# First attention's loop on one core: query projections cut in two halves, with transpositions and scores between them

## The chip, the cores and the metric

The kernel runs on one core of a Trainium2 chip. The metric is the device time of one execution in microseconds (us). Engines are named as in the profile: PE is the matmul engine (TensorE), PEld its weight loads, DVE is VectorE, ACT is ScalarE, POOL is GpSimd and SP is SyncE, which issues nearly all transfers.

## The reference

A model of two layers on 256 tokens of 1024 features. Layer 0 mixes with a sparse attention of 16 heads that share one key and one value head; layer 1 with a dilated attention. After each mixer stands an expert layer: 64 experts with 8 chosen for a token, and a shared one. The part that the change touches, cut to what matters:

```python
q, k, v, qi, ki, wi = jnp.split(x @ w_in, ...)      # q: 16 heads of 128; k, v: one head
# idx: the 64 best keys of each query, by an index score
logits = jnp.einsum('bthe,btke->bhtk', q_b, k_g) * A_HEAD_DIM ** -0.5
logits = logits + t5_bias(rel_bias, ...)             # a bias by distance and head
p = jax.nn.softmax(logits, axis=-1)
o = jnp.einsum('bhtk,btke->bthe', p, v_g)
return o.reshape(bsz, seq, A_Q) @ w_o                # output projection
```

All is float32. The kernel keeps its precision in the projections by splitting each operand in an upper part and a rest, both of type fp32r, and by adding three products: upper by upper, upper by rest, rest by upper.

## The kernel before, in words

A prelude computes the index scores, the chosen keys (as a mask `sel` over all keys), the keys `kT`, the values `v_a` and the queries of step 0. Then `attention_phase` runs the heads in 8 passes (`STEPS`) of two heads each. It is written out by hand: each engine has its own list of instructions, and semaphores tie them together. Nothing reorders work; an instruction that waits holds all behind it on its engine.

For step j and head c (0 or 1) the chain is: the query projection `a_project` (24 matmuls: 3 products times 8 blocks of 128 features), its evacuation by ACT into `q_a`, the scores (`logits`, two blocks of rows), on DVE the bias and the maximum, on ACT the exponentials, on DVE the normalising, on PE three transpositions (`trans`), on ACT the copy into `pT`, on PE the product with the values (`pv`), and after both heads ACT's copy of the output into `oT`. In pass j, PE projects the queries of step j + 1 and finishes the heads of step j. The query weights of step j + 2 are loaded as 1 MB into `raw`, split by ACT into `wq_hi` (`a_upper`) and by DVE into `raw_low` (`a_lower`), in two buffers that alternate.

SP issues the loads in one queue: `a_pair` waits until the projections of step j - 2 are done (`pr_done`), loads the query weights of step j, and then two tiles of bias. After the pairs for steps 2 and 3 come the first four output weights (`wo`, 1 MB each), then the pairs for steps 4 to 7, and after the last projection six units of the experts' weights. POOL adds the mask to the bias tiles. After the loop, the output projection takes eight units of weights; ACT splits each unit and the outputs that go with it (`out_upper`), DVE makes the rests.

Of the kernel before, what the change touches and what calls it, by code (L numbers as in the profile page):

```python
# [16 lines left out]
P = 128  # L17
# [28 lines left out]
def build(nc, t, out):  # L46

    with ExitStack() as ctx:
# [115 lines left out]
        def attention_phase(sem, old, tag, G, scale, pieces, project, load_first, load_loop, load_after, bias_ready, bias_of,  # L164
                      q_of, k_of, v_of, evac_piece, o_step, o_chunks, wo_view, wo_units, ar, far,
                      upper, lower, upper_at, lower_at, first_lowers, second_logits, w_hi_at, w_hi_size,
                      extra_pool=None, first_done=False):
# [39 lines left out]
            def loop(eng, stage):  # L207

                for j in range(STEPS):
                    stage(j, j % 2, j // 2)  # L210

            def split(eng, part, table, at, j, b, half):

                for ahead, i in table.get(at, ()):
                    if not (isinstance(j, int) and j + ahead >= STEPS):
                        part(eng, j + ahead, (b + ahead) % 2, half + (b + ahead) // 2, i)

            with nc.Block() as block:
# [20 lines left out]
                def _(pe):  # L239
                    def piece(j, b, half, i):  # L240
                        wait(pe, pr_free, PP * j + i - 1)
                        project(pe, j, b, half, i).then_inc(pr_done, 1)

                    def logits(j, b, c):
                        r = 2 * j + c
                        pe.wait_ge(pr_free, PP * j + PP)
                        wait(pe, stt_done, r - 1 if G == 1 else r)
                        for g in range(G):
                            bank = psum[:, 2 + (c if G == 1 else g), :]
                            for a in range(TC):  # L250
                                last = pe.matmul(bank[:, a * P:a * P + P * (a + 1)], q_of(b, c, g, a), k_of(b, c, g, a),
                                                 start=True, stop=True)
                        last.then_inc(qk_done, 1)
# [21 lines left out]
                    def stage(j, b, half):  # L275

                        more = not (isinstance(j, int) and j == STEPS - 1)
                        for c in range(2):
                            r = 2 * j + c
                            for i in range(c * PP // 2, (c + 1) * PP // 2):  # L280
                                if i == second_logits:
                                    logits(j, b, 1)
# [1360 lines left out]
        def a_project(pe, j, b, half, i, bank=0):  # L1643
            if i == 0:
                pe.wait_ge(wq_lower, j + 1)
# [357 lines left out]
```

## Time and profile before

| What | Time, us |
|---|---|
| median of 3 runs (1585.72 to 1587.0) | 1585.97 |
| the profiled execution | 1587.38 |
| its span in the profile | 1585.7 |
| passes 0 to 7 and the tail of the loop | 61.48 to 152.08 |
| output projection | 152.08 to 199.63 |
| first experts begin | about 240 |

Times in the profile are counted from the start of the span. A pass is counted here from the first matmul of its query projection; pass 7 has none, and is counted from the end of pass 6. The granted clock is the share of PE's full 2.4 GHz.

### The profile page before, as it was taken

The numbers are of one execution on the slowest core, as the hardware profiler recorded it, in microseconds if no ns is written. First come the engines' busy times: TensorE is split into PE (matmuls) and PEld (weight loads), VectorE is DVE, ScalarE is ACT, GpSimd is POOL, SyncE is SP. The second block draws the span as 40 slices with busy tenths as digits, with TensorE's granted clock in tenths as the row PEclk, the third lists the DMA queues.
The fourth block names the chain that finished last, engine by engine and source line by source line (L and its number), as shares of the span: only waits on it lengthen the run. The fifth ranks groups of instructions, "written<-read, shape, count | busy, mean of one in ns | idle before, by whom it ended". The sixth has DMA issues, their size and how long they took to land. (4 is left out here: it accounts for less than half of the span.)

```text
span 1585.7 us, 21102 instructions
## 1 busy us (share of the span) xinstructions
PE 1507.2 (95%) x8724; PEld 935.1 (59%) x8724; DVE 517.9 (33%) x873; ACT 449.0 (28%) x881; POOL 16.0 (1%) x21
## 2 busy tenths in 40 slices
PE   8888969999999999997999999999999999999995
PEld 6776845454454554544899999864554544545542
DVE  2655461111121121114645565562121211211214
ACT  3344322112121121115454455431121121211211
POOL 0110000000000000000000000000000000000000
PEclk9998979999999999998999999999999999999998
DMA  6355385999999999995577765376999999999980
GB/s 231 93 197 196 106 356 219 404 416 422 419 418 417 421 420 418 415 403 148 217 209 165 184 183 126 136 314 253 392 421 421 420 416 420 417 417 419 421 367 27
DMA packets 85904, 494.16 MB, mean 312 GB/s; under 512 B 9292, under 2 KB 26252, under 8 KB 31277
## 3 DMA queue, kind: packets, MB, share of 16 engines
q1 hardware_dynamic: 85804, 492.75, 80.3%
q8 instruction: 73, 1.20, 0.3%
q14 instruction: 27, 0.21, 0.0%
HBM read 491.57 MB, written 1.15 MB: 311 GB/s over the span
## 5 line engine op out<-in xcount | busy, mean ns | idle before, releaser
L1499 PE MATMUL psum<-ring,m_X 128*64 128x512 f32 x2048 | 452.2, 594 | 0.0
L1499 PEld LDWEIGHTS psum<-ring,m_X 128*64 128x64 f32 x2048 | 141.7, 137 | 255.8 <-issue 255.8
L1519 PE MATMUL psum<-ring,m_s_s_hid 128*64 128x512 f32 x1024 | 230.7, 592 | 1.0 <-issue 1.0
L1389 DVE SCALAR_TENSOR_TENSOR m_s_s_act<-m_s_s_sig,m_s_slot_gate,psum 128x256 f32<-128x256 f32 x64 | 30.8, 481 | 465.0 <-ACT m_s_s_sig L1312 465.0
L1519 PEld LDWEIGHTS psum<-ring,m_s_s_hid 128*64 128x64 f32 x1024 | 73.8, 137 | 146.1 <-issue 146.1
L1399 DVE TENSOR_TENSOR m_s_y_lo<-psum,m_s_y_hi 128x512 fp32r<-128x512 f32 x128 | 88.6, 692 | 159.8 <-ACT m_s_y_hi L1331 159.8
L1312 ACT ACTIVATE m_s_s_sig<-psum 128x256 f32<-128x256 f32 x64 | 24.5, 383 | 393.6 <-PE psum L1499 393.6
L1331 ACT ACTIVATE m_s_y_hi<-psum 128x512 fp32r<-128x512 f32 x128 | 76.5, 597 | 156.9 <-PE psum L1519 156.9
L1470 PE MATMUL psum<-m_s_pick,xh 128*128 128x256 f32 x512 | 103.9, 284 | 6.9 <-DVE m_s_pick L1379 6.9
L1527 PE MATMUL psum<-m_s_y_hi,m_s_pickT 128*128 128x512 f32 x256 | 108.3, 423 | 1.7 <-DVE m_s_y_lo L1399 1.7
L1470 PE MATMUL psum<-m_s_pick,xl 128*128 128x256 f32 x512 | 103.6, 284 | 0.0
L1527 PE MATMUL psum<-m_s_y_lo,m_s_pickT 128*128 128x512 f32 x256 | 100.8, 394 | 0.0
L1470 PEld LDWEIGHTS psum<-m_s_pick,xh 128*128 128x128 f32 x512 | 88.2, 192 | 18.6 <-DVE m_s_pick L1379 8.6
L1374 DVE COPY m_X<-psum 128x512 f32<-128x512 f32 x64 | 44.3, 692 | 163.7 <-PE psum L1470 163.7
L1906 DVE TENSOR_TENSOR raw_low<-raw,b_w_hi 128x3072 fp32r<-128x3072 f32 x24 | 80.4, 3352 | 47.6 <-ACT b_w_hi L1901 47.6
L1527 PEld LDWEIGHTS psum<-m_s_y_hi,m_s_pickT 128*128 128x128 f32 x256 | 48.0, 187 | 61.9 <-DVE m_s_y_lo L1399 56.3
L1470 PEld LDWEIGHTS psum<-m_s_pick,xl 128*128 128x128 f32 x512 | 79.8, 192 | 0.0
L1901 ACT ACTIVATE b_w_hi<-raw 128x3072 fp32r<-128x3072 f32 x24 | 66.5, 2769 | 11.8 <-DMA raw<-in_b_w_in_parts 11.8
L1305 ACT ACTIVATE m_s_pickT<-psum 128x256 fp32r<-128x256 f32 x64 | 24.7, 386 | 143.7 <-PE psum L1482 143.7
L1299 ACT ACTIVATE m_X<-psum 128x512 f32<-128x512 f32 x64 | 38.2, 597 | 91.2 <-PE psum L1470 91.2
L522 PE MATMUL psum<-xTh,b_w_hi 128*128 128x256 f32 x384 | 56.1, 289 | 0.0
L522 PE MATMUL psum<-xTh,raw_low 128*128 128x256 f32 x384 | 53.2, 281 | 0.0
(248 smaller groups left out, 1695.9 us busy)
## 6 DMA issues: line engine op xcount, KB each, us to landing
ring<-in_moe_w_gate SPq DMA_DIRECT2D x128, 1024.0 KB, 12.3
ring<-in_moe_w_up SPq DMA_DIRECT2D x128, 1024.0 KB, 14.3
ring<-in_moe_w_down SPq DMA_DIRECT2D x128, 1024.0 KB, 8.6
raw<-in_b_w_in_parts SPq DMA_DIRECT2D x24, 1536.0 KB, 7.7
raw<-in_a_w_q SPq DMA_DIRECT2D x8, 1024.0 KB, 5.1
a_wo<-in_a_w_o SPq DMA_DIRECT2D x8, 1024.0 KB, 7.5
b_bias<-bias_lines SPq DMA_DIRECT2D x16, 384.0 KB, 9.6
b_wo<-in_b_w_o SPq DMA_DIRECT2D x4, 1024.0 KB, 12.7
```

What stands on the lines that cost most here:

```text
L522: last = pe.matmul(psum[:, i % 2, 0:SEQ], wk[:, k, (i % 3) * P:(i % 3) * P + P], x[:, k, :], **flags)
L1299: act.activation(X[:, qb, 2 * r:2 * r + 2, :, :].rearrange("p k c s -> p (k c s)"), R0, ACT.Copy)\
L1331: act.activation(yh[:, m, :], psum[:, 6 + m, :], ACT.Copy).then_inc(sm["yhi"], 1)
L1374: dve.tensor_copy(X[:, qb, 2 * r:2 * r + 2, :, :].rearrange("p k c s -> p (k c s)"), R1).then_inc(sm["x_dve"], 1)
L1389: dve.scalar_tensor_tensor(out=av[:, :], in0=sig[:, :], scalar=gsl[:, p.b:p.b + 1], in1=psum[:, 4 + p.b, D_EXPERT:], op0=ALU.mult, op1=ALU ...
L1399: dve.tensor_tensor(yl[:, m, :], psum[:, 6 + m, :], yh[:, m, :].bitcast(F32), ALU.subtract)\
L1470: last = pe.matmul(psum[:, 6 + r % 2, kk * 4 * SLOTS:(kk + 1) * 4 * SLOTS], x[:, a, 2 * r + kk, :], pick[:, qb, a, :], start=(s == 0 and a ...
L1499: last = pe.matmul(psum[half(x), 4 + p.b, :].rearrange("p (i f) -> p i f", i=2), X[:, p.qb, k, 2 * p.b + x, :], ring[:, at:at + 2, k * D_E ...
L1519: last = pe.matmul(psum[half(x), 6 + m, :], hid[:, j, half(x)], down_weights(p.slot, x, j, m), start=(j == 0), stop=(j == 1))
L1527: last = pe.matmul(psum[:, 2 * a + m, :], pickT[:, p.b, a * P:a * P + P], y[:, m, :], start=False, stop=(final and s == 1), skip_group_che ...
L1901: act.activation(wb_hi[:, i, :], raw_flat[:, s, :], ACT.Copy).then_inc(wb_upper[i], 1)
L1906: dve.tensor_tensor(raw_low_flat[:, s, :], raw_flat[:, s, :], wb_hi[:, i, :].bitcast(F32), ALU.subtract).then_inc(wb_lower[i], 1)
```

## The change

The loop over passes is written anew for this attention alone.

- PE: each projection of 24 matmuls is cut in two halves of 12. In pass j the order is: first half for head 0 of step j + 1, transpositions of head 0, second half, product of head 0; first half for head 1, scores of step j + 1's head 0, transpositions of head 1, second half, product of head 1, scores of step j + 1's head 1. The scores of step 0's two heads both stand ahead of the loop.
- ACT: the copy into `pT` for head 0, exponentials of head 1, evacuation of head 0's projection, both half splits of the query weights, copy for head 1, evacuation for head 1, exponentials of the next step's head 0, and the copy of the output.
- DVE: the part up to the maximum (`chain`) and the normalising are separate functions; the next step's chain for head 0 stands between the two halves of the rest split.
- The splits `a_upper` and `a_lower` work on halves of 1024 columns, so there are 16 of each where there were 8. The projection waits for both halves. The first two steps' splits stand in the prelude, also as halves.
- In the last pass, ACT splits the first output weights after head 1's exponentials, not before them.
- SP's and POOL's lists stay as they are.

On PE, one pass in the middle of the loop. L1649 and L1647 are the projection, L261 and L250 the transpositions, L271, L272 and L260, L261 the product with the values, L251 and L240 the scores. Before:

```order
L1649 MATMUL psum<-xTh,a_wq_hi 128x256 x8
L1649 MATMUL psum<-xTl,a_wq_hi 128x256 x8
L1649 MATMUL psum<-xTh,raw_low 128x256 x8
L261 MATMUL psum<-ident,a_prob 128x128 x3
L271 MATMUL psum<-a_pT,a_v 128x256
L272 MATMUL psum<-a_pT,a_v 128x128
L1649 MATMUL psum<-xTh,a_wq_hi 128x256 x8
L1649 MATMUL psum<-xTl,a_wq_hi 128x256 x8
L1649 MATMUL psum<-xTh,raw_low 128x256 x8
L261 MATMUL psum<-ident,a_prob 128x128 x3
L251 MATMUL psum<-a_kT,a_q 128x128
L251 MATMUL psum<-a_kT,a_q 128x256
```

The same engine and place now:

```order
L1647 MATMUL psum<-xTh,a_wq_hi 128x256 x8
L1647 MATMUL psum<-xTl,a_wq_hi 128x256 x4
L250 MATMUL psum<-ident,a_prob 128x128 x3
L1647 MATMUL psum<-xTl,a_wq_hi 128x256 x4
L1647 MATMUL psum<-xTh,raw_low 128x256 x8
L260 MATMUL psum<-a_pT,a_v 128x256
L261 MATMUL psum<-a_pT,a_v 128x128
L1647 MATMUL psum<-xTh,a_wq_hi 128x256 x8
L1647 MATMUL psum<-xTl,a_wq_hi 128x256 x4
L240 MATMUL psum<-a_kT,a_q 128x128
L240 MATMUL psum<-a_kT,a_q 128x256
L250 MATMUL psum<-ident,a_prob 128x128 x3
```

Twelve matmuls now stand between the transpositions and the product that needs their copy, and the scores of head 0 have moved into the second projection.

On ACT, one pass in which query weights are split. L328 and L310 are exponentials, L1854 and L1855 the evacuation, L341 and L317 the copy into `pT`, L1637 and L1633 the split, L350 and L339 the copy of the output. Before:

```order
L328 ACTIVATE a_prob,a_ssum<-a_scores,a_nmax 128x128
L328 ACTIVATE a_prob,a_ssum<-a_scores,a_nmax 128x256
L1854 ACTIVATE a_q<-psum 128x256
L341 ACTIVATE a_pT<-psum 128x384
L1637 ACTIVATE a_wq_hi<-raw 128x2048
L328 ACTIVATE a_prob,a_ssum<-a_scores,a_nmax 128x128
L328 ACTIVATE a_prob,a_ssum<-a_scores,a_nmax 128x256
L1854 ACTIVATE a_q<-psum 128x256
L341 ACTIVATE a_pT<-psum 128x384
L350 ACTIVATE a_oT<-psum 128x512
```

Now, from the copy for head 0 on:

```order
L317 ACTIVATE a_pT<-psum 128x384
L310 ACTIVATE a_prob,a_ssum<-a_scores,a_nmax 128x128
L310 ACTIVATE a_prob,a_ssum<-a_scores,a_nmax 128x256
L1855 ACTIVATE a_q<-psum 128x256
L1633 ACTIVATE a_wq_hi<-raw 128x1024 x2
L317 ACTIVATE a_pT<-psum 128x384
L1855 ACTIVATE a_q<-psum 128x256
L310 ACTIVATE a_prob,a_ssum<-a_scores,a_nmax 128x128
L310 ACTIVATE a_prob,a_ssum<-a_scores,a_nmax 128x256
L339 ACTIVATE a_oT<-psum 128x512
```

The split has moved from between the two heads' exponentials to behind both the exponentials and the evacuation, and ahead of head 1's copy.

On DVE, the same passes. L392 and L377 are the reciprocal, L395 and L380 the normalising, L383 and L365 the bias, L387 and L369 the maximum, L390 and L372 its sign, L1641 and L1637 the rests. Before, from head 1's chain on:

```order
L383 SCALAR_TENSOR_TENSOR a_scores<-psum,a_bias_sel 128x384
L387 TENSOR_REDUCE a_smax<-a_scores 128x1 x2
L390 TENSOR_SCALAR a_nmax<-a_smax 128x2
L392 RECIPROCAL a_sinv<-a_ssum 128x2
L395 TENSOR_SCALAR a_prob<-a_prob,a_sinv 128x128
L395 TENSOR_SCALAR a_prob<-a_prob,a_sinv 128x256
L1641 TENSOR_TENSOR raw_low<-raw,a_wq_hi 128x2048
```

Now, from head 1's normalising on:

```order
L377 RECIPROCAL a_sinv<-a_ssum 128x2
L380 TENSOR_SCALAR a_prob<-a_prob,a_sinv 128x128
L380 TENSOR_SCALAR a_prob<-a_prob,a_sinv 128x256
L1637 TENSOR_TENSOR raw_low<-raw,a_wq_hi 128x1024
L365 SCALAR_TENSOR_TENSOR a_scores<-psum,a_bias_sel 128x384
L369 TENSOR_REDUCE a_smax<-a_scores 128x1 x2
L372 TENSOR_SCALAR a_nmax<-a_smax 128x2
L1637 TENSOR_TENSOR raw_low<-raw,a_wq_hi 128x1024
```

The next step's chain stands between the halves of the rest. The core of the diff, without what the rows show:

```diff
+                    chain(0, 0)
+                    for j in range(STEPS):
+                        normalise(j, 0)
+                        chain(j, 1)
+                        normalise(j, 1)
+                        if j + 2 < STEPS:
+                            lower(dve, j + 2, 0)
+                        if j + 1 < STEPS:
+                            chain(j + 1, 0)
+                        if j + 2 < STEPS:
+                            lower(dve, j + 2, 1)
...
+                        else:
+                            out_upper(0)
...
-            if i == 0:
-                pe.wait_ge(wq_lower, j + 1)
+            if half == 0 and i == 0:
+                pe.wait_ge(wq_lower, 2 * j + 2)
```

## Rows read from the trace of the kernel before

**Rows 1.** Passes 0, 2, 4, 7: length, engines' busy us, PEclk, DMA, GB/s.

```profile
61.48:73.22 11.74, 9.71 (x72) 8.83 (x71) 7.21 (x17) 5.50 (x14) 4.59 (x5) 1.00 0.47 140
...
83.45:99.87 16.42, 11.10 (x72) 10.19 (x71) 6.88 (x18) 6.20 (x16) 1.95 (x2) 0.90 0.79 282
...
110.08:120.31 10.23, 9.50 (x73) 8.82 (x71) 6.13 (x16) 5.84 (x15) 1.97 (x2) 1.00 0.46 137
...
140.76:152.08 11.32, 5.10 (x17) 3.16 (x15) 5.99 (x15) 6.13 (x15) 0.00 (x0) 0.65 1.01 423
```

**Rows 2.** Waits of SP's queue, 100 to 700: total us, times, longest.

```profile
SPq L1146 <- PE psum L1519: 349.8, 29, 12.4
```

**Rows 3.** Timeline of pass 4: start, us, what; in brackets idle before.

```profile
110.08 1.30 PE L1649 MATMUL psum<-xTh,a_wq_hi 128*128 128x256 f32 x8
...
111.22 1.11 PE L1649 MATMUL psum<-xTl,a_wq_hi 128*128 128x256 f32 x8
...
111.94 0.17 DVE L392 RECIPROCAL a_sinv<-a_ssum 128x2 f32<-128x2 f32 x1 [1.05 <-ACT a_prob L328]
...
112.60 0.55 DVE L383 SCALAR_TENSOR_TENSOR a_scores<-psum,a_bias_sel 128x384 f32<-128x384 f32 x1
...
113.12 0.49 PE L261 MATMUL psum<-ident,a_prob 128*128 128x128 f32 x3
...
113.38 0.38 ACT L1854 ACTIVATE a_q<-psum 128x256 f32<-128x256 f32 x1 [1.47 <-PE psum L1649]
...
113.83 0.17 DVE L390 TENSOR_SCALAR a_nmax<-a_smax 128x2 f32<-128x2 f32 x1
...
114.19 0.70 PE L271 MATMUL psum<-a_pT,a_v 128*128 128x256 f32 x2 [0.58 <-ACT a_pT L341]
...
114.87 1.19 PE L1649 MATMUL psum<-xTh,a_wq_hi 128*128 128x256 f32 x8
...
117.79 0.49 PE L261 MATMUL psum<-ident,a_prob 128*128 128x128 f32 x3
...
118.43 0.92 PE L251 MATMUL psum<-a_kT,a_q 128*128 128x128 f32 x4
```

**Rows 4.** Timeline of pass 0.

```profile
65.98 0.55 PE L261 MATMUL psum<-ident,a_prob 128*128 128x128 f32 x3 [1.30 <-DVE a_prob L395]
...
70.90 0.35 SPq L1632 DMA_DIRECT2D raw<-in_a_w_q  x1
...
72.28 2.53 SPq L223 DMA_DIRECT2D a_wo<-in_a_w_o  x4
```

**Rows 5.** Timeline from the end of pass 1 into pass 2.

```profile
81.12 0.34 SPq L1632 DMA_DIRECT2D raw<-in_a_w_q  x1
...
92.42 1.91 ACT L1637 ACTIVATE a_wq_hi<-raw 128x2048 fp32r<-128x2048 f32 x1 [4.93 <-DMA raw<-in_a_w_q]
...
96.05 0.65 PE L261 MATMUL psum<-ident,a_prob 128*128 128x128 f32 x3 [4.74 <-DVE a_prob L395]
...
97.77 1.06 PE L271 MATMUL psum<-a_pT,a_v 128*128 128x256 f32 x2
```

**Rows 6.** Timeline of pass 7.

```profile
143.16 0.55 PE L261 MATMUL psum<-ident,a_prob 128*128 128x128 f32 x3 [2.05 <-DVE a_prob L395]
...
144.13 1.90 ACT L357 ACTIVATE a_wo_up<-a_wo 128x2048 fp32r<-128x2048 f32 x1
...
148.12 2.28 DVE L403 TENSOR_TENSOR a_wo_low<-a_wo,a_wo_up 128x2048 fp32r<-128x2048 f32 x1
...
150.32 0.69 DVE L406 TENSOR_TENSOR a_oT_low<-a_oT,a_oT_up 128x512 fp32r<-128x512 f32 x1
```

**Rows 7.** Two stretches at a low granted clock (PEclk).

```profile
96.50:99.50 3.00, 3.00 (x12) 2.64 (x12) 2.93 (x5) 0.69 (x2) 0.00 (x0) 0.50 0.21 53
...
144.50:157.50 13.00, 9.41 (x24) 6.90 (x25) 6.41 (x7) 6.33 (x10) 0.00 (x0) 0.50 0.80 338
```

**Rows 8.** DMA issues, 107 to 117: size, us to landing.

```profile
raw<-in_a_w_q SPq DMA_DIRECT2D x1, 1024.0 KB, 4.9
```

More of the change, by code:

```diff
@@ L205, in attention_phase @@
             SL, ST, OT = psum[:, 2:5, :], psum[:, 5:7, :], psum[:, 7, :]
[L207 to L216, printed above, removed]
             with nc.Block() as block:
@@ L239, in _, with piece, logits @@
                 def _(pe):
[L240 to L244, printed above, removed]
-                        r = 2 * j + c
[L246 to L252, printed above, removed]
+                    def piece(j, i, half):
+                        if half == 0:
+                            wait(pe, pr_free, PP * j + i - 1)
+                        last = project(pe, j, i, half)
+                        if half == 1:
+                            last.then_inc(pr_done, 1)
+                    def logits(j, c):
+                        r = 2 * j + c
+                        pe.wait_ge(pr_free, PP * j + c + 1)
+                        wait(pe, stt_done, r - 1)
+                        for a in range(TC):
+                            last = pe.matmul(psum[:, 2 + c, a * P:a * P + P * (a + 1)], q_of(j % 2, c, 0, a), k_of(j % 2, c, 0, a),
+                                             start=True, stop=True)
                         last.then_inc(qk_done, 1)
@@ new lines, in evac, with exps @@
+                        evac_piece(act, j % 2, i).then_inc(pr_free, 1)
+                    def exps(j, c):
+                        r = 2 * j + c
+                        act.wait_ge(max_done, r + 1)
+                        wait(act, tr_done, r - 1)
+                        for a in range(TC):
+                            act.activation(prob[:, c, :, a * P:a * P + P * (a + 1)], S[:, c, :, a * P:a * P + P * (a + 1)],
+                                           ACT.Exp, bias=nmax[:, c, a:a + 1], accum_out=ssum[:, c, a:a + 1]).then_inc(ex_done, 1)
@@ new lines, in turned, with stage @@
+                    def turned(j, c):
+                        r = 2 * j + c
+                        act.wait_ge(tr_done, r + 1)
+                        wait(act, pv_done, r - 1)
+                        act.activation(pT[:, c, :], ST[:, c, 0:LINE], ACT.Copy).then_inc(pt_ev, 1)
+                    def stage(j):
+                        more = j < STEPS - 1
+                        turned(j, 0)
+                        exps(j, 1)
+                        if more:
+                            evac(j + 1, 0)
+                        else:
+                            out_upper(0)
+                        if j + 2 < STEPS:
+                            for x in range(2):
+                                upper(act, j + 2, x)
+                        turned(j, 1)
+                        if more:
+                            evac(j + 1, 1)
+                            exps(j + 1, 0)
+                        act.wait_ge(pv_done, 2 * (j + 1))
```

172 lines of the change are left out of this document (69 added, 103 removed).

## The prediction

> **What bounds the kernel now.** I read the table of stretches first, to place the first attention's loop in the span. Pass 0 starts at 61.48 us, pass 7 ends at 152.08, where the output projection starts; passes 3 to 6 last 10.2 us each, and in them PE is busy 9.5 of 10.2 us [rows 1]. Two passes stand out: pass 2 with 16.42 us, and pass 7 with 11.32 us and PE busy for 5.10 of them [rows 1]. Then I asked whether time won here reaches the end. From the loop's end on, each stage waits for the one before it. In the experts SP's loads wait for PE, 349.8 us in 29 waits [rows 2], and the waits of that stretch name none of PE for a load. So I let a gain in the loop shift all that follows by the same amount.
>
> The timeline of pass 4 shows what a pass consists of [rows 3]. PE does 24 projection matmuls (110.08 to 113.12), a transposition, the product with v from 114.19, 24 more matmuls, a transposition at 117.79, scores at 118.43, and then the second product and the second scores. Between the transposition at 113.12 and the product at 114.19 it waits 0.58 us for ScalarE's copy of the transposed probabilities. The reader is to see that PE sets the pass, with two short holes in it, while DVE and ACT have room: 6.1 and 5.8 of 10.2 us in such a pass.
>
> In pass 2 it is a transfer: the weights for step 4 were issued at 81.12 and ScalarE began to split them at 92.42, after 4.93 us of waiting; an undisturbed load lands in 4.9 us [rows 5, 8]. Four 1 MB loads of output weights, issued at 72.28, stand ahead of it in SP's queue [rows 4].
>
> **The change part by part.** The sum is made against the profiled execution, 1587.38 us with a span of 1585.7; it lies 1.41 above the median of the runs, 1585.97, and I carry the difference over to the median.
>
> Passes 3 to 6, the holes. A transposition alone takes some 0.45 us (its row says 0.49 with its modelled tail), so the first hole is 114.19 - 113.12 - 0.45 = 0.62 and the second 118.43 - 117.79 - 0.45 = 0.19 us [rows 3]. In the new order 12 matmuls (12 x 0.119 = 1.43 us; 16 of them lie between 111.22 and 113.12) lie behind each transposition, longer than the copy that ended the hole; and the scores of the next step's first head come after half a projection, so the evacuation they need is old. Both holes go, 0.81 us. Against that a pass has two more changes from one kind of matmul to another. A run of 8 after scores takes 111.22 - 110.08 = 1.14 us [rows 3] against 8 x 0.119 = 0.95 within a run, so a change costs at most 0.19 and at least nothing; I take 0.1 each, since no more than one of the new changes follows scores. Gain 0.81 - 0.2 = 0.6 a pass, 4 x 0.6 = 2.4 us; bounds 0.43 and 0.81, or 1.7 and 3.2. The Trainium skill (TensorE: Matmul & The Clock Gate, Part 2, the step on LDWEIGHTS) says that the next weights are loaded while the present matmul runs. By it a change would cost nothing, the four passes would give 3.2 us and the sum below would be -4.2; the row with 1.14 says that here it does cost.
>
> What is late next there? I followed a pass of 9.6 us from its first matmul (0). PE: half, transposition at 1.6, half, product at 3.6, half from 4.3, scores 5.7, transposition 6.4, half, product 8.4, scores 9.0. DVE's chain takes 1.4 (112.60 to 114.00), exponentials 1.05, normalising 0.66 [rows 3]. The exponentials of head 0 end at 0.4 and its normalising at 1.1: 0.5 us ahead of the transposition. The copy ends at 2.6, head 1's exponentials at 3.7, the evacuation at 4.1. Then the two half splits: 256 columns take ScalarE 0.38 and 2048 take 1.91 [rows 3, 5], so 1024 take about 1.03, and the halves 2.05 instead of 1.91; on DVE 512 take 0.69 and 2048 take 2.28 [rows 6], so a half takes 1.22. First half split by 5.1, its rest by 6.4, chain of the next head to 8.0, second rest by 9.2, 0.4 ahead of the next pass. So these splits cost nothing, with 0.4 us of cover. The weights are issued about 1.0 us before the pass starts and land 4.9 us later [rows 8], at 3.9; they are wanted at 4.1. That cover is thinnest.
>
> Pass 0. The softmax of the first head decides when its transposition may start, 65.98 [rows 4], and nothing in the change makes that earlier. PE used to fill that time with 24 matmuls and wait 1.30 us; now it has 12 (done at 61.48 + 1.14 + 0.48 = 63.1) and waits 2.88. Afterwards it has to do, before the projections of step 1 are complete, what it did before less the 0.62 hole, plus 12 matmuls with their change (1.5), a set of scores (0.6: the two products and two scores of a pass share what transpositions, runs and holes leave of 10.23) and a transposition (0.45): 2.0 us later. This is where SP waits: the load for step 3 (70.90) and behind it, in the same queue, the four output loads and step 4's weights. I expect that whole queue to move by the 2.0 us. (POOL's adding of the bias follows loads of the same queue, but is wanted a pass later.) Whether the clock falls in the wait of 2.88 is unknown: after 1.30 it stayed at 1.00 in this pass [rows 1]; after 2.05 us in pass 7 the stretch from 144.5 ran at 0.50, that is 1.2 of 2.4 GHz, and after 4.74 in pass 2 the one from 96.5 to 99.5 [rows 5 to 7]. 2.88 is above the 2.05, but in pass 7 more waits stood close by, and here matmuls follow without a break; I hold a fall for twice as likely as none. A fall would make some 3.1 us of matmul time at half speed, 1.5 us lost; bounds 0 and 1.7. I take 1.5, so the queue is 3.5 us late.
>
> Pass 2. The load for step 4 still lands late, at 92.42 + 3.5. Before, 7.45 us passed from there to the first matmul of pass 3 (99.87). Now: half split 1.03, its rest 1.22, chain 1.4, second rest 1.22, handovers 0.15, 5.05 us: 2.4 less. Behind ScalarE's wait stand its copy for head 1, an evacuation and the next exponentials, so PE waits for that copy before step 2's second product; it resumes 2.5 us after the landing, and at 0.50 needs 99.87 - 97.77 = 2.1 us [rows 5] for product and scores, done by 4.6. That wait is about as long as the 4.74 us before, so the clock falls as it did, and may still be low when pass 3 starts: 0.5 us, bounds 0 and 1.7. In sum -1.9.
>
> Pass 7 has no projection. Before, ScalarE split output weights (144.13, 1.90, and the outputs after it) between the copy for head 0 and the exponentials of head 1, and the output projection began 11.32 us after the pass did. Now head 0 is normalised at 1.0 in the pass, head 1's chain ends at 2.4, its exponentials at 3.45, the two splits (2.3) at 5.8; DVE's rests of 2.28 and 0.69 [rows 6] end at 8.4, and the product of head 1 at half clock with its evacuation at 8.7. 11.3 - 8.7 = 2.6 gained; at 9.6 it is 1.7, at 8.4 it is 2.9.
>
> The split weights ahead of the loop (four half conversions instead of two, on ScalarE and DVE) lie under other engines' waits in the prelude; 0, or 0.2 without that cover. Nothing else of the kernel changes.
>
> Sum: +3.5 (pass 0) - 1.9 - 2.4 - 2.6 = -3.4 us. 1587.38 - 3.4 = 1584.0 for an execution like the profiled one, 1585.97 - 3.4 = 1582.6 against the median.
>
> **The rivals.**
> (a) The clock survives pass 0. For it: 1.30 us did no harm. Against it: 2.05 us did. Then 1.5 us less is lost: -4.9, 1581.1.
> (b) The loads pace passes 4 and 5. A pass then lasts landing + 4.1 us, and decides above 5.5 us of landing. For it: 0.2 us of cover. Against it: 4.9 measured. At 6.0 us two passes lose 0.5 each: -2.4, 1583.6.
> (c) Slower: the clock that falls in pass 2 does not come back with pass 3. In pass 7 it stayed at 0.50 over the 13.0 us from 144.5 to 157.5 [rows 7]; with 13.65 us of matmuls at half speed, 6.8 us are lost in place of the 0.5: +2.9, 1588.9. It decides from some 7.8 us of slow matmuls on. Against it: after the present wait in pass 2 it came back within the 4 us to pass 3, with PE as busy as it will be.
> (d) The order isn't what limits, or what is won is absorbed further on (the experts' stream of weights): 0, 1586.0. Against it: SP waits for PE there, not PE for the loads.
>
> **How the numbers follow.** Chances: forecast 0.53, (a) 0.25, (b) 0.10, (c) 0.06, (d) 0.06. A measurement of this kernel tells about 0.2%, 3.2 us, from no change. The forecast lies on that edge, so half of it counts as faster (0.27), nearly all of (a) (0.23), and a little of (b) (0.03): 0.53. Slower by as much is only half of (c) and a little unknown: 0.04. The rest, 0.43, is within. Range: best ends, +2.0 - 2.4 - 3.2 - 2.9 = -6.5, 1579.5; the worst, +3.7 - 0.7 - 1.7 - 1.7 = -0.4, 1585.6. It covers (a) and (b) and leaves (c) and (d) out.
>
> **What would show it.** In the new trace: passes 3 to 6 at 9.6 us without a wait between transposition and product; PE waiting 2.9 us in pass 0 and a granted clock of 0.50 behind it (or 1.00: rival a); the load for step 3 issued 2 to 3.5 us later; ScalarE waiting for step 4's weights, with pass 3 5 us behind their landing; the output projection 8.7 us after pass 7 starts. I am wrong if the queue doesn't move with pass 0, if a pass stays above 10 us, or if the experts' part changes its length.

## The result, and the profile after

The changed kernel took 1578.18 us (median of 4 runs, 1574.64 to 1579.81) beside 1586.49 us of the kernel before: ratio 0.9943, 95% interval 0.9929 to 0.9956, that is 8.3 us less. The forecast was 3.4 us less, 1582.6, with a range from 1579.5 to 1585.6: the direction was right, and the gain more than twice the forecast. A second measurement (below) gave 1580.17, ratio 0.9958 (0.9946 to 0.9969), 6.5 us less. The profiled execution took 1579.81 us, its span is 1578.1 instead of 1585.7.

Passes 0, 2, 5 and 7 after, in the view of [rows 1] (length, busy us of PE, PEld, DVE, ACT, POOL, granted clock, DMA share, GB/s):

```profile
64.72:76.03 11.31, 10.16 (x73) 9.28 (x71) 8.92 (x21) 6.55 (x19) 3.49 (x4) 0.95 0.41 117
85.25:101.83 16.58, 10.81 (x72) 9.59 (x71) 7.20 (x18) 6.09 (x16) 2.94 (x2) 0.84 0.86 326
120.96:130.13 9.17, 9.17 (x70) 8.70 (x71) 6.47 (x16) 5.67 (x16) 2.18 (x2) 1.00 0.48 147
138.97:147.50 8.53, 4.10 (x17) 2.51 (x15) 5.57 (x12) 5.63 (x13) 0.00 (x0) 0.82 0.99 385
```

Pass 5 lasts 9.17 us and the view shows PE busy for all of it, where the 10.23 of [rows 1] had 0.7 us of gaps; the ends of matmuls are modelled, though, and the next view shows that PE waits at the end of this pass. Passes 3, 4 and 6 last 9.66, 9.47 and 8.84 us. (Pass 7 is counted from 0.47 us after the start of the last scores, as it was before.) Pass 2 is as long as ever, pass 7 shorter by 2.8 us. The timeline of pass 5 answers to [rows 3]:

```profile
120.96 1.19 PE L1647 MATMUL psum<-xTh,a_wq_hi 128*128 128x256 f32 x8
121.99 0.64 PE L1647 MATMUL psum<-xTl,a_wq_hi 128*128 128x256 f32 x4
...
122.47 0.49 PE L250 MATMUL psum<-ident,a_prob 128*128 128x128 f32 x3
122.71 0.72 PE L1647 MATMUL psum<-xTl,a_wq_hi 128*128 128x256 f32 x4
...
123.27 1.11 PE L1647 MATMUL psum<-xTh,raw_low 128*128 128x256 f32 x8
...
124.22 0.59 PE L260 MATMUL psum<-a_pT,a_v 128*128 128x256 f32 x2
...
125.78 1.22 DVE L1637 TENSOR_TENSOR raw_low<-raw,a_wq_hi 128x1024 fp32r<-128x1024 f32 x1 [0.65 <-ACT a_wq_hi L1633]
...
126.29 0.82 PE L240 MATMUL psum<-a_kT,a_q 128*128 128x128 f32 x4
126.65 2.18 POOL L1831 TENSOR_TENSOR a_bias_sel<-a_bias,a_sel 128x384 f32<-128x384 f32 x2 [6.99 <-DMA a_bias<-bias_lines]
...
126.94 0.49 PE L250 MATMUL psum<-ident,a_prob 128*128 128x128 f32 x3
127.19 0.72 PE L1647 MATMUL psum<-xTl,a_wq_hi 128*128 128x256 f32 x4
...
128.44 0.42 DVE L372 TENSOR_SCALAR a_nmax<-a_smax 128x2 f32<-128x2 f32 x1
...
128.77 1.21 DVE L1637 TENSOR_TENSOR raw_low<-raw,a_wq_hi 128x1024 fp32r<-128x1024 f32 x1
...
130.10 0.30 PEld L1647 LDWEIGHTS psum<-xTh,a_wq_hi 128*128 128x128 f32 x2 [0.25 <-issue]
```

Three things matter here. No wait stands in front of the product at 124.22. PE goes on 0.25 us after a transposition starts (122.47 to 122.71, 126.94 to 127.19), where I had taken 0.45 for it. And the next pass waits for DVE's second rest: that ends at 129.98, the weight loads of the next projection start 0.12 us later, after 0.25 us of idling, and PE at 130.13. In pass 4 they idle for 0.45 us.

The start of the loop, pass 0 and the change to pass 3, which answer to [rows 4, 5]; before them the row of the kernel before from which its loop is counted:

```profile
60.29 0.89 PE L251 MATMUL psum<-a_kT,a_q 128*128 128x128 f32 x4 [1.24 <-ACTq L362]
```

```profile
62.45 2.84 PE L240 MATMUL psum<-a_kT,a_q 128*128 128x128 f32 x8 [2.76 <-ACTq L350]
...
68.12 0.55 PE L250 MATMUL psum<-ident,a_prob 128*128 128x128 f32 x3 [1.09 <-DVE a_prob L380]
...
74.60 0.35 SPq L1625 DMA_DIRECT2D raw<-in_a_w_q  x1
...
96.11 2.00 ACT L1633 ACTIVATE a_wq_hi<-raw 128x1024 fp32r<-128x1024 f32 x2 [7.03 <-DMA raw<-in_a_w_q]
...
97.16 2.94 POOL L1831 TENSOR_TENSOR a_bias_sel<-a_bias,a_sel 128x384 f32<-128x384 f32 x2 [13.21 <-DMA a_bias<-bias_lines]
97.20 2.04 DVE L1637 TENSOR_TENSOR raw_low<-raw,a_wq_hi 128x1024 fp32r<-128x1024 f32 x1 [7.78 <-ACT a_wq_hi L1633]
...
98.54 1.22 PE L260 MATMUL psum<-a_pT,a_v 128*128 128x256 f32 x2 [5.41 <-ACT a_pT L317]
...
101.83 1.92 PE L1647 MATMUL psum<-xTh,a_wq_hi 128*128 128x256 f32 x8 [0.36 <-DVE raw_low L1637]
```

The loop began 2.2 us later than in the profile of before, in a prelude whose order of work is the same (only its four splits are halved): the granted clock was at 0.50 over another stretch of it. Of the twelve experiments seven began their loop between 59.6 and 60.3 us, one at 60.6 and four between 62.5 and 63.0, and the new prelude ends at either; the two profiles with the old one ended at 60.3 and 59.6, which doesn't tell whether it also ends late. From the first scores to the weights of step 4 it took 33.66 us (before 92.42 - 60.29 = 32.13), and from there to pass 3 5.72 (before 7.45). In pass 7, which answers to [rows 6], the transposition no longer waits 2.05 us, and the split of the output weights stands behind the exponentials:

```profile
140.14 0.55 PE L250 MATMUL psum<-ident,a_prob 128*128 128x128 f32 x3 [0.73 <-DVE a_prob L380]
...
142.33 1.89 ACT L346 ACTIVATE a_wo_up<-a_wo 128x2048 fp32r<-128x2048 f32 x1
...
145.17 1.22 PE L260 MATMUL psum<-a_pT,a_v 128*128 128x256 f32 x2 [1.36 <-ACT a_pT L317]
...
147.50 0.79 PE L293 MATMUL psum<-a_wo_up,a_oT_up 128*128 128x512 f32 x1 [0.69 <-ACT a_oT L339]
```

The loop, from the first scores to the output projection, takes 85.05 us instead of 91.79: 6.7 less. Outside it the two profiles differ by +2.2 (prelude), -1.8 (from the output projection to the first experts), and -1.2 in all that follows; with the loop that makes the 7.6 us between the spans.

### The profile page after: what moved, and what is told of

It reads as the page before. It is cut to its first block and busy times, and to the rows that moved or that the text cites. A ratio compares the mean times of both kernels' runs of the same rounds, so it can differ in the third digit from the quotient of the medians.

```text
span 1578.1 us, 21112 instructions
## 1 busy us (share of the span) xinstructions
PE 1504.1 (95%) x8724; PEld 933.8 (59%) x8724; DVE 521.9 (33%) x881; ACT 449.3 (28%) x889; POOL 18.2 (1%) x21
```

## The experiments

Single executions of a kernel differ by up to 6 us, while the loop of the changed kernel came out within 0.1 us in its two profiles. So the loop's own length and the length of pass 5 are given from each trace (one execution each), beside the times. All ratios are against the kernel before, whose medians beside them lay between 1586.3 and 1586.7.

| Kernel | loop, us | pass 5, us | median, us | ratio (95%) |
|---|---|---|---|---|
| before | 91.79 | 10.22 | 1586.49 | 1 |
| changed | 85.05 | 9.17 | 1578.18 | 0.9943 (0.9929 to 0.9956) |
| changed, again | 85.16 | 9.17 | 1580.17 | 0.9958 (0.9946 to 0.9969) |
| PE's order back | 93.34 | 11.51 | 1585.94 | 0.9999 (0.9988 to 1.0009) |
| ACT's and DVE's order back | 103.20 | 12.45 | 1600.11 | 1.0082 (1.0064 to 1.0101) |
| last pass's order back | 87.16 | 9.17 | 1581.56 | 0.9974 (0.9961 to 0.9986) |
| pass 0 with a whole projection | 84.95 | 9.21 | 1579.29 | 0.9954 (0.9938 to 0.9971) |
| splits undivided | 88.08 | 10.00 | 1581.77 | 0.9973 (0.9963 to 0.9983) |
| POOL's addition late | 87.64 | 9.66 | 1581.10 | 0.9961 (0.9946 to 0.9975) |
| head 1 whole | 90.58 | 10.66 | 1582.92 | 0.9980 (0.9970 to 0.9991) |
| head 0 whole | 89.00 | 10.94 | 1582.75 | 0.9983 (0.9974 to 0.9993) |
| before, output loads spread | 86.43 | 10.23 | 1580.56 | 0.9964 (0.9953 to 0.9975) |
| changed, output loads spread | 78.59 | 9.17 | 1572.21 | 0.9911 (0.9898 to 0.9924) |
| the same, pass 0 whole | 77.98 | 9.41 | 1570.44 | 0.9907 (0.9890 to 0.9924) |

**Which half of the change shortens a pass?** Two kernels each undo one half. The first puts PE's order back:

```diff
                         for c in range(2):
                             if more:
                                 piece(j + 1, c, 0)
-                                if c == 1:
-                                    logits(j + 1, 0)
+                                piece(j + 1, c, 1)
                             trans(2 * j + c, c, 0)
-                            if more:
-                                piece(j + 1, c, 1)
+                            if c == 1 and more:
+                                logits(j + 1, 0)
                             pv(2 * j + c, j, j % 2, c, 0)
```

> Only TensorE's order in the loop goes back: each projection whole (24 matmuls) ahead of the transposition, the next step's first scores behind the second transposition; ScalarE and VectorE keep the new order. Theory (the holes behind the transpositions were 0.8 and 0.4 us long, and the halves fill them): passes 3 to 6 go from some 9.2 to 10.2 us, four times +1.0; pass 0 needs 12 matmuls less behind its transposition, so the load for step 3 and all behind it come 1.5 us earlier; pass 7 stays at 8.4. Loop 85.1 + 4.0 - 1.5 = 87.6 us, time about 1580.7. Rival 1 (the holes are 0.6 us a pass as I had predicted, and the rest is the clock's doing): passes at 9.7 to 9.8, loop 85.9. Rival 2 (the new order on ScalarE and VectorE shortens the pass): passes stay near 9.2, loop 83.6.

The second puts the order of ACT and DVE back; the splits stay halved:

```diff
-                        turned(j, 0)
-                        exps(j, 1)
+                        exps(j, 0)
                         if more:
                             evac(j + 1, 0)
+                        turned(j, 0)
...
-                        normalise(j, 0)
-                        chain(j, 1)
-                        normalise(j, 1)
+                        for c in range(2):
+                            chain(j, c)
+                            normalise(j, c)
```

> TensorE keeps the halves, ScalarE and VectorE go back to the order of the kernel before (exponentials, evacuation, copy for each head; splits behind head 0's copy; in the last pass the output split ahead of head 1's exponentials). Theory: the evacuation then stands ahead of the copy on ScalarE, and it needs the second half of the projection, so the copy no longer runs beside that half: a hole of about 1 us (0.4 evacuation, 0.5 copy, handovers) in front of each product, passes 3 to 6 at 10.6 to 11.2 us, pass 7 at 11.3, loop at or above that of the kernel before (91.8), time 1586 or more. Rival (the halves on TensorE alone bring the gain of the passes): passes at 9.2 to 9.6, loop 88 to 89.

Both passes are longer than the 10.2 us of the kernel before: 11.51 with ACT's and DVE's new order alone, 12.45 with PE's new order alone, 9.17 with both. All three guesses for the first kernel were wrong: the hole comes back, and a longer wait with it, at the pass's start, for DVE's rest of the query weights. Its timeline in pass 4 (1.27 us in front of the pass, 0.58 in front of the product):

```profile
111.08 1.19 PE L1646 MATMUL psum<-xTh,a_wq_hi 128*128 128x256 f32 x8 [1.27 <-DVE raw_low L1636]
...
114.00 0.49 PE L250 MATMUL psum<-ident,a_prob 128*128 128x128 f32 x3
...
115.08 0.70 PE L260 MATMUL psum<-a_pT,a_v 128*128 128x256 f32 x2 [0.58 <-ACT a_pT L316]
```

The second did what was expected of it, and more: the evacuation (122.49) stands between PE's second half and the copy, and PE waits 0.85 us for the copy in front of each product. Its timeline in pass 4:

```profile
122.49 0.38 ACT L1850 ACTIVATE a_q<-psum 128x256 f32<-128x256 f32 x1 [2.84 <-PE psum L1642]
...
122.77 0.48 ACT L317 ACTIVATE a_pT<-psum 128x384 f32<-128x384 f32 x1
...
123.30 0.70 PE L260 MATMUL psum<-a_pT,a_v 128*128 128x256 f32 x2 [0.85 <-ACT a_pT L317]
...
126.84 0.55 PE L250 MATMUL psum<-ident,a_prob 128*128 128x128 f32 x3 [0.54 <-DVE a_prob L379]
```

So neither half of the change is a gain by itself; the price of one is paid by the other.

**Which of PE's two halves?** To find where the 1.27 us come from, each head alone gets its whole projection back.

```diff
                             if more:
                                 piece(j + 1, c, 0)
-                                if c == 1:
-                                    logits(j + 1, 0)
+                                if c == 1:
+                                    piece(j + 1, c, 1)
                             trans(2 * j + c, c, 0)
                             if more:
-                                piece(j + 1, c, 1)
+                                if c == 0:
+                                    piece(j + 1, c, 1)
+                                else:
+                                    logits(j + 1, 0)
```

> One edit against the changed kernel, on TensorE: head 1's projection stands whole ahead of head 1's transposition, and the next step's first scores behind it, as before the change; head 0 keeps its halves. Theory (each hole by itself: from a transposition's start to the next instruction 0.25 us, so the one of head 1 was 118.43 - 117.79 - 0.25 = 0.39 us, and a half behind it costs 0.08): passes 4 to 6 go from 9.2 to 9.5 us, unless ScalarE's later copy for head 1 makes the next pass wait; loop 85.1 + 7 x 0.3 at most, about 86.5. Rival (only the pair of halves works, as with both projections whole, 11.5 us): passes at 10 or more, loop 90.

The rival was right: 10.66 us. The timeline of pass 4 shows why, and it isn't the hole:

```profile
117.71 0.82 PE L240 MATMUL psum<-a_kT,a_q 128*128 128x128 f32 x4
...
118.63 0.56 DVE L368 SCALAR_TENSOR_TENSOR a_scores<-psum,a_bias_sel 128x384 f32<-128x384 f32 x1 [1.93 <-issue]
...
119.94 1.22 DVE L1640 TENSOR_TENSOR raw_low<-raw,a_wq_hi 128x1024 fp32r<-128x1024 f32 x1
```

The scores come 7.07 us after the pass's start (110.64), not 5.33. DVE, whose list has the next step's chain between its two rests, stands idle for 1.93 us, its second rest ends late, and PE waits 1.27 us for that at the start of the next pass, as long as with both projections whole. Head 0 alone:

```diff
                                 if c == 1:
                                     logits(j + 1, 0)
+                                else:
+                                    piece(j + 1, c, 1)
                             trans(2 * j + c, c, 0)
-                            if more:
+                            if more and c == 1:
                                 piece(j + 1, c, 1)
```

> One edit against the changed kernel, on TensorE: head 0's projection stands whole ahead of head 0's transposition, head 1 keeps its halves. Theory: the hole in front of head 0's product comes back, 0.8 us; but ScalarE's list begins its pass with the copy for head 0, so head 1's exponentials, the evacuation, both splits and VectorE's second rest come 1.5 us later as well, and the next pass waits for that rest: passes at 11.2 to 11.5 us as with both projections whole, loop about 93. Rival (the hole alone): passes at 10.0, loop 89 to 90.

Here both things that the theory names appear, the hole (0.58 us for the copy) and the wait for DVE's rest, in the timeline of pass 5. The second was smaller than forecast, 0.81 us at the ends of passes 4 and 5; pass 3 ended without it and was 9.87 us long, and the loop came out at 89.0, where the rival had it.

```profile
119.94 1.19 PE L1649 MATMUL psum<-xTh,a_wq_hi 128*128 128x256 f32 x8 [0.81 <-DVE raw_low L1639]
...
123.93 0.70 PE L260 MATMUL psum<-a_pT,a_v 128*128 128x256 f32 x2 [0.58 <-ACT a_pT L319]
```

**The halves of the splits.** The splits in the loop are whole again:

```diff
-                            for x in range(2):
-                                upper(act, j + 2, x)
+                            upper(act, j + 2, 2)
...
-                            lower(dve, j + 2, 0)
+                            lower(dve, j + 2, 2)
                         if j + 1 < STEPS:
                             chain(j + 1, 0)
-                        if j + 2 < STEPS:
-                            lower(dve, j + 2, 1)
```

> One edit against the changed kernel: the splits of the query weights in the loop are whole again (2048 columns on ScalarE, then 2048 on VectorE, the next step's chain behind them). Theory: the chain of the next step's head 0 ends some 1.3 us later in each pass with a split (0 to 5), by more than the 0.4 us of cover that I had reckoned; the next pass's first transposition waits, and passes 3 to 5 go from 9.2 to about 9.9 us, pass 6 to 9.9 and pass 7 unchanged; loop about 88, time 1581. Rival (the cover is large enough): passes stay at 9.2, loop 85.

As the theory had it: loop 88.08, passes 10.0 to 10.5 us, with PE waiting for the next head's normalising (1.07 us in pass 6), because the next step's chain (131.40) stands behind the whole rest:

```profile
128.79 2.69 DVE L1634 TENSOR_TENSOR raw_low<-raw,a_wq_hi 128x2048 fp32r<-128x2048 f32 x1 [1.39 <-ACT a_wq_hi L1630]
...
131.40 0.55 DVE L364 SCALAR_TENSOR_TENSOR a_scores<-psum,a_bias_sel 128x384 f32<-128x384 f32 x1
...
134.65 0.55 PE L250 MATMUL psum<-ident,a_prob 128*128 128x128 f32 x3 [1.07 <-DVE a_prob L379]
```

**Pass 7.**

```diff
                         turned(j, 0)
+                        if not more:
+                            out_upper(0)
                         exps(j, 1)
                         if more:
                             evac(j + 1, 0)
-                        else:
-                            out_upper(0)
```

> One edit against the changed kernel: in the last pass the split of the first output weights stands ahead of head 1's exponentials again. Theory: all of pass 7's gain is this order; the pass goes from 8.4 to 10.7 to 11.4 us (split 1.9 and the outputs after it 0.4, and what the low clock adds), all else as it was, loop 87.4 to 88.1, time about 1580.9. Rival (the pass gained because the chain of head 0 came earlier): it stays below 9.5, loop below 86.3.

Neither: pass 7 takes 9.97 us (137.21 to 147.18). The order of the output split is worth 9.97 - 8.53 = 1.4 us. The other 11.32 - 9.97 = 1.35 fit head 0's exponentials, which now stand at the end of ACT's list for the pass before: the first wait of pass 7 is 0.73 us here too, where [rows 6] have 2.05, 1.32 more. This execution began its loop at 60.02 us at full clock, and shows what the forecast for pass 0 had described, a long wait and a low clock behind it (timeline, then the stretch from 66.0 to 68.0):

```profile
65.70 0.90 PE L250 MATMUL psum<-ident,a_prob 128*128 128x128 f32 x3 [2.72 <-DVE a_prob L380]
...
73.45 0.34 SPq L1625 DMA_DIRECT2D raw<-in_a_w_q  x1
...
94.14 2.00 ACT L1633 ACTIVATE a_wq_hi<-raw 128x1024 fp32r<-128x1024 f32 x2 [6.65 <-DMA raw<-in_a_w_q]
...
95.23 1.23 DVE L1637 TENSOR_TENSOR raw_low<-raw,a_wq_hi 128x1024 fp32r<-128x1024 f32 x1 [7.38 <-ACT a_wq_hi L1633]
95.35 2.92 POOL L1831 TENSOR_TENSOR a_bias_sel<-a_bias,a_sel 128x384 f32<-128x384 f32 x2 [10.98 <-DMA a_bias<-bias_lines]
```

```profile
66.00:68.00 2.00, 2.00 (x11) 2.00 (x10) 0.90 (x4) 1.36 (x5) 0.00 (x0) 0.50 0.35 50
```

**Pass 0.**

```diff
+                            if j == 0 and c == 0:
+                                piece(1, 0, 1)
                             trans(2 * j + c, c, 0)
-                            if more:
+                            if more and (j or c):
                                 piece(j + 1, c, 1)
```

> One edit against the changed kernel: in pass 0 the first projection stands whole ahead of the first transposition, halves only from there on. Theory: the transposition waits for the softmax anyway, so 12 matmuls less lie behind it; the load for step 3, the four output loads and the load for step 4 come 1.5 us earlier, and with them pass 3; loop 83.6, time 1576.7. If the clock is low when pass 0 starts, the 24 matmuls outlast the softmax and the gain shrinks towards 0. Rival (the landing for step 4 is not tied to the issue for step 3): loop stays at 85.1, and only the stretch of pass 0 changes.

The condition came true: the clock was low at the loop's start (62.94), the 24 matmuls lasted at least as long as the softmax (no wait in front of the transposition), and the load for step 3 was issued 74.68 - 62.94 = 11.74 us after the loop began, 0.4 earlier than in the changed kernel (12.15). Loop 84.95. What pass 0 costs at full clock this run can't say.

**The changed kernel again.**

> The changed kernel once more, in more runs beside the kernel before on one chip. Theory (loop -6.7 us; what the first traces show besides lies outside the changed part and comes from where the clock happens to fall): prelude at 60.1 or 62.6 us by chance, loop 85 to 87 us, output projection to first experts 85.3 to 87.2 us in both kernels alike, time 6 to 8 us below the kernel before. Rival (the change also shortens what follows the loop): the stretch from the output projection to the first experts stays 1.5 us or more below the 87.2 us of the kernel before in every run, time 8 us or more below.

The loop is 85.16 us and the time 6.5 us below, as the theory had them. But the stretch from the output projection to the first experts takes 85.6 us, 1.6 less than the 87.2 of the kernel before, which is the rival's mark; its 8 us or more were not reached. In the other traces that stretch is 87.2 to 87.3 us in the three kernels with ACT's and DVE's old order, and 85.1 to 85.8 in ten of the eleven with the new one (86.8 in the other). In the profile of before the granted clock is still 0.50 at 157.5, 5.4 us into the output projection [rows 7]; in that of after the low stretch ends soon after 151.0, less than 4 us into it:

```profile
145.00:151.00 6.00, 5.14 (x12) 3.99 (x13) 3.86 (x3) 3.03 (x4) 0.00 (x0) 0.50 1.01 426
```

A second low stretch stands ahead of the first experts: 0.50 from 202.3 to 219.1 us in the profile of before, from 199.1 to 212.6 in that of after. In the kernel with 86.8 us (output loads spread, below) it is as long as before, 188.3 to 205.2. So part of the gain lies behind the loop, as less time at the low clock, and it goes with the order of ACT and DVE, even where the loop is no shorter: with PE's order back the loop is 1.5 us longer than before and the time the same. Why the order shortens these stretches was not tried.

**The wait in pass 2.** Pass 2 stayed at 16 us. The output loads are taken out of its way: one behind each of the pairs for steps 4 to 7.

```diff
                     load_first(sp, pr_done)
-                    for u in range(4):
-                        sp.dma_start(wo[:, u, :, :], wo_view(u)).then_inc(wo_in[u], 16)
-                    load_loop(sp, pr_done, stt_done)
+                    def load_out(u):
+                        sp.dma_start(wo[:, u, :, :], wo_view(u)).then_inc(wo_in[u], 16)
+                    load_loop(sp, pr_done, load_out)
...
             for j in range(4, STEPS):
                 a_pair(sp, pr_done, j, j % 2)
+                load_out(j - 4)
```

> One edit against the changed kernel, in SP's list alone: the first four output loads (1 MB each) stand behind the pairs for steps 4, 5, 6 and 7, one each, and no longer all ahead of the pair for step 4. Theory (the output loads, and nothing else, make pass 2 long): the load for step 4 lands 5 us after its issue, ScalarE no longer waits 7 us for it, the clock doesn't fall there, pass 2 lasts 9.2 to 9.5 us in place of 16.6; loop about 77.8, time about 1571. Rival 1 (the loads only move the wait: the pair behind each output load then lands late): passes 4 to 6 grow by 1 us or more each, loop 80 to 82. Rival 2 (what is won is lost again in the output projection, which waits for its weights): loop 78, but the stretch behind it 5 us longer, time 1576 or more.

Pass 2 (83.59 to 93.29) takes 9.70 us at full clock, and ACT begins to split the weights of step 4 without a wait, 5.0 us after their issue:

```profile
82.55 0.35 SPq L1625 DMA_DIRECT2D raw<-in_a_w_q  x1
...
83.93 0.69 SPq L211 DMA_DIRECT2D a_wo<-in_a_w_o  x1
87.53 2.01 ACT L1633 ACTIVATE a_wq_hi<-raw 128x1024 fp32r<-128x1024 f32 x2
```

```profile
83.59:93.29 9.70, 9.36 (x73) 8.76 (x71) 7.26 (x18) 6.58 (x18) 2.68 (x3) 1.00 0.87 264
```

The loop takes 78.59 us and the kernel 1572.21, 0.9911 of before; this beats both kernels. The same edit on the kernel before:

> The kernel before with the output loads spread in SP's list, one behind each pair for steps 4 to 7. Theory (the output loads make pass 2 long in the kernel before too): pass 2 goes from 16.4 to 10.2 us, loop 91.8 - 6.2 = 85.6, time about 1580; the whole change is then worth 85.6 - 78.6 = 7 us on top of it, as it is without. Rival (in the kernel before the transfer hides other waits): pass 2 stays above 12 us, loop 88 or more.

Its time is 1580.56: by itself the order of the loads is worth 5.9 us, nearly as much as the whole change. With it in both kernels the loops differ by 86.43 - 78.59 = 7.8 us, without it by 6.7. So the two gains add up, and the change is worth rather more (1.1 us in these single profiles) without the wait in pass 2 that it leaves in place. With pass 0's edit on top:

> The changed kernel with the output loads spread and pass 0's first projection whole ahead of its transposition. Theory: with no transfer in pass 2, pass 0 counts in full: 12 matmuls less behind the first transposition, 1.2 to 1.5 us; where the prelude ends at 60 us and the clock falls in pass 0, the wait there shrinks from 2.7 to 1.3 us and the fall may stay away. Loop 76.5 to 78 in place of 78.6, time 1570 to 1572. Where the prelude ends at 62.6, the slow 24 matmuls outlast the softmax and nothing is won. Rival (pass 0 is limited by something later, the second scores or the evacuation): loop 78.6.

Loop 77.98, time 1570.44, ratio 0.9907 (0.9890 to 0.9924) beside 0.9911 (0.9898 to 0.9924): the two can't be told apart. In the profiled execution the clock was again low during the first scores (0.50 from 60.3 to 63.6 us), and nothing was waited for in front of the first transposition, so this run doesn't price pass 0 at full clock either.

**DVE and POOL.** In pass 2 of the changed kernel a half rest took 2.04 us where I had reckoned 1.22.

```diff
                 if not first:
                     pool.wait_ge(stt_done, 2 * j - 2)
+                    pool.wait_ge(wq_lower, 2 * j + 2)
```

> One edit against the changed kernel: from step 2 on GpSimd adds the mask to the bias of a step only after VectorE has made both rests of that step's query weights. Theory (VectorE's rest took 2.04 us in pass 2, not 1.22, because GpSimd's addition had begun just before it): the rest takes 1.22 us there, GpSimd's two additions 1.95 in place of 2.94, pass 3 starts 5.4 us after step 4's weights are there and not 5.7, loop 0.3 us shorter. Rival (the memory is slowed by the landing loads): the rest takes 2 us again.

The rest takes 1.23 us, POOL's additions 1.96, and pass 3 starts 100.25 - 95.34 = 4.9 us after the landing, not 5.7. But the loop is longer, 87.64 us: POOL's addition now runs into the next head's normalising, which takes 1.64 us instead of 0.55, and PE waits 0.41 us for it in passes 1, 2, 4, 5 and 6:

```profile
110.79 1.96 POOL L1832 TENSOR_TENSOR a_bias_sel<-a_bias,a_sel 128x384 f32<-128x384 f32 x2 [8.56 <-DVE raw_low L1637]
...
111.26 1.64 DVE L380 TENSOR_SCALAR a_prob<-a_prob,a_sinv 128x128 f32<-128x128 f32 x2
...
112.96 0.33 PE L250 MATMUL psum<-ident,a_prob 128*128 128x128 f32 x1 [0.41 <-DVE a_prob L380]
```

## Why the prediction was wrong

| Step | forecast, us | measured, us |
|---|---|---|
| pass 0, up to step 4's landing | +3.5 | +1.5 |
| pass 2, after the landing | -1.9 | -1.7 |
| passes 3 to 6 | -2.4 | -3.7 |
| pass 7 | -2.6 | -2.8 |
| the loop | -3.4 | -6.7 |
| from the output projection to the experts | 0 | -1.8 |

(Passes 3 to 6: 138.97 - 101.83 = 37.14 us, before 140.76 - 99.87 = 40.89. "Changed, again" gives the same to 0.2 us: +1.5, -1.7, -3.6, -2.8, -1.6. The forecast's -1.9 is -2.4 up to pass 3 and 0.5 lost to a low clock behind its start; measured, that loss stands in the third row: the first eight matmuls of pass 3 take 1.92 us by their row instead of the 1.19 of pass 5.)

**The step that failed first is the size of the holes**, "a transposition alone takes some 0.45 us (its row says 0.49 with its modelled tail)". PE goes on 0.25 us after a transposition starts. By that the holes were 114.19 - 113.12 - 0.25 = 0.82 and 118.43 - 117.79 - 0.25 = 0.39, 1.21 together instead of 0.81. The other term held: a half behind a transposition takes 0.56 us for its first 4 matmuls (122.71 to 123.27) instead of 0.48 within a run, 0.08 for a change against the 0.1 taken. 1.21 - 0.16 = 1.05 a pass, or 4.2 us for the four, of which 3.7 came. The bound of 0.81 lay too low for the same reason. What was mis-sized was not the change of kind.

By the Trainium skill's rule on loading weights (TensorE: Matmul & The Clock Gate, Part 2) a change costs nothing, and the four passes would have given 3.2 us as forecast, or 4.8 with the holes as they are. Here a change cost the 0.08 us.

**That pass 5 went from 10.22 to 9.17, by just 1.05, is partly luck.** Two things that the forecast had no term for about cancel in it. On PE, the first product and head 0's scores each take 0.11 to 0.12 us less up to the next instruction than before (124.22 to 124.78 for 114.19 to 114.87, 126.29 to 126.94 for 118.43 to 119.19). Against that, PE waits at the pass's end for DVE's second rest. The four passes became shorter by 0.55, 0.76, 1.05 and 1.39 us: pass 3 begins at a low clock, passes 4 and 5 end with that wait, and pass 6, behind which no weights are left to split, has neither.

**The same 0.45 stands in pass 0.** Counted with 0.25 for a transposition and 0.82 for the hole, the added work there is 1.5 + 0.6 + 0.25 - 0.82 = 1.5 us, not 2.0; from the first transposition to the load for step 3 it took 74.60 - 68.12 = 6.48 us, before 70.90 - 65.98 = 4.92: 1.56 more. With the fall of the clock that did not come, this is the +3.5 that measured +1.5.

**The fall of the clock in pass 0, 1.5 us, did not come in this execution.** That was rival (a), held at 0.25, and its coming was chance: in these traces the fall goes with what I hadn't considered, the clock at the loop's start, and that was low in some executions and full in others. In the changed kernel's two profiles it fell to 0.50 during the scores; scores and first half took 68.12 - 1.09 - 62.45 = 4.6 us, PE waited 1.09 us and not 2.88, and no second fall followed. In the four experiments that kept head 0's halves in pass 0 and began at full clock, scores and half took 3.0 us (65.70 - 2.72 - 60.02), PE waited 2.7 us, and the clock fell to 0.50 (1.2 of 2.4 GHz) each time. There the load for step 3 came 12.7 to 13.6 us after the loop's start, 2 to 3 us later than before (10.6). Yet with the last pass's order back pass 3 began 39.5 us after the loop's start, in the changed kernel 39.4: of the 2.8 us by which the load for step 3 was late, 2.0 reached step 4's landing (34.12 us after the loop's start, before 32.13), and the rests weren't held up. So the whole +3.5 failed even where the clock did fall. The rival's 1581.1 was still too high, since the holes were in it at the old size and nothing was in it for the stretch behind the loop.

**What held.** Pass 2, in its path: the weights of step 4 landed late, PE resumed 98.54 - 96.11 = 2.4 us after the landing (forecast 2.5), and the changed order took 5.72 us from there to pass 3. The forecast was 5.05; the half rest that POOL held up (2.04 instead of 1.22) makes the difference, and with POOL's addition late it was 4.9. Pass 7, in size (2.8 for 2.6) and in both its causes: its first transposition comes 1.17 us into the pass, and the split stands behind the exponentials. The loads didn't pace a pass, so rival (b) didn't come in any run.

**What held only in part: PE sets the pass.** In the pass that was followed the second rest ended at 9.2 us, 0.4 ahead of the next pass. In pass 5 it ends at 9.02 and PE starts 0.15 us later, which isn't cover but the hand-over: with PE's order back PE also starts 0.15 us behind a rest for which it waits 1.27. What makes the rest late in passes 4 and 5 is POOL's addition, which the forecast had only as wanted a pass later, not as holding DVE up. DVE's sign of the maximum, 0.17 us elsewhere, takes 0.42 in pass 5 (128.44) and ends as POOL does (126.65 + 2.18 = 128.83); in pass 4 it takes 0.62. That is 0.25 and 0.45 more, as much as the weight loads idle. With POOL's addition late the sign takes 0.17 in each pass, and the loads idle for 0.03 us at the end of passes 4 and 5.

Nor did (c) come: the clock was at 0.50 from 97 to 103 us and at 1.00 from 103.5 on, soon after pass 3 began. Against (d), from the first experts to the query projections of layer 1 it took 517.8 us in place of 517.9, so the gain of the loop was not lost there.

**Nothing of the kernel outside the loop was to change**, and that failed too: the 1.8 us behind the loop were seen, at 1.4 to 2.1, in ten of the eleven profiles with the new order on ACT and DVE, and go with less time at 0.50; why is open. The prelude's 2.2 us and the 1.2 us further on did not repeat as a pattern: "changed, again" has +2.6 in the prelude and nothing further on, and other kernels with the same prelude have -0.3 in it.

## What to carry to other kernels

Measure a hole from the start of an instruction to the start of the one behind it in a place where nothing is waited for, not from the end that a pipelined engine's row shows; an error of 0.2 us came back twice in every pass here. Where a pass is reordered on several engines, follow the whole cycle for each edit alone as well: here each half of the change made the pass longer by 1.3 to 2.2 us, and both together made it 1.0 us shorter. And look at what stands ahead of a late load in its queue: moving four loads gained nearly as much (5.9 us) as rewriting the loop (6.5 to 8.3). Last, when one engine's holes are filled, ask which engine ends the pass now: here it was DVE with its last rest.

## What the runs showed of the hardware

DVE and POOL don't slow each other in proportion; one holds the other up. In pass 2 of the changed kernel POOL began 0.04 us ahead of DVE, and DVE's half rest took 2.04 us instead of 1.22: 0.82 more, most of one addition of POOL's (0.98). With the last pass's order back DVE began 0.12 us ahead: it took 1.23, and POOL's two additions 2.92 instead of 1.95. Where POOL's additions lay under the normalising, two operations of 0.55 us in all took 1.64, and in pass 5 of the changed kernel the sign of the maximum, 128 x 2 numbers, took 0.42 instead of 0.17. The Trainium skill (SBUF — State Buffer, "SBUF: two separate sides") says that the two engines share a pair of ports, which the first to start holds for its whole instruction while the other stands still. These rows agree. I had not expected it to reach a normalising with one input tensor, and it decided the run with POOL's addition moved.

In the changed prelude the same list of work ended at about 60 or at about 62.6 us, with the granted clock at 0.50 in different stretches of it. That moves the start of the loop by 2.5 us, three quarters of the gain that I had forecast.
